# Attention scores of a decoder layer in two passes over 128 rows, with fillers dealt out anew

**Profile.** How to read it: one execution, slowest core, us unless ns; L and a number is a source line. 1 busy time by engine, 2 the same in 40 slices (tenths; PEclk the granted TensorE clock), 3 DMA queues, 4 the chain that set the end, 5 groups by cost and what they waited for, 6 DMA issues and landing times.

```text
span 1130.3 us, 15634 instructions
## 1 busy us (share of the span) xinstructions
PE 1106.8 (98%) x6057; PEld 948.1 (84%) x6065; DVE 769.8 (68%) x1074; ACT 543.2 (48%) x870; POOL 2.7 (0%) x6
## 2 busy tenths in 40 slices
PE   8999999999999999999999999999999999999996
PEld 6888899988998788877777778788898899889985
DVE  6876378745878778678765556667774588637863
ACT  6554155533653456567654443425452355415541
POOL 0000000000000000000000000000000000000000
PEclk9999999999999999999999999999999999999997
DMA  8223233333324212111121113422233323323222
GB/s 288 94 75 112 74 113 112 113 93 93 103 71 126 75 39 75 57 56 47 38 67 65 52 54 97 143 93 94 96 103 101 104 84 112 96 92 112 93 57 75
DMA packets 34440, 102.99 MB, mean 91 GB/s; under 512 B 4160, under 2 KB 7616, under 8 KB 34368
## 3 DMA queue, kind: packets, MB, share of 16 engines
q1 hardware_dynamic: 34368, 102.01, 28.3%
HBM read 99.90 MB, written 2.10 MB: 90 GB/s over the span
## 4 chain that ended last, share of the span: by engine, by line
PE 88%; DVE 4%; ACT 3%; issue 2%; SPq 1%; DMA 1%; POOL 0%; POOLq 0%; DVEq 0%; ACTq 0%
PE acc_pair L1209 25%; PE acc_pair L1211 25%; PE acc_pair L1210 25%; PE pair_bank L1209 2%; PE pair_bank L1211 2%; PE pair_bank L1210 2%; PE bank L1209 1%; PE bank L1211 1%; PE bank L1210 1%; ACT rope L648 1%; DVE w_lo L791 1%; ACT w_hi L489 1%; PE bank L1217 1%; PE bank L1219 1%; DMA w_raw<-in_w13a 1%
## 5 line engine op out<-in xcount | busy, mean ns | idle before, releaser
L1209 PE MATMUL acc_pair<-xg_hi,w_hi 128*128 128x512 f32 (+1 forms) x693 | 265.8, 384 | 1.7 <-DVE w_lo L1022 1.7
L1210 PE MATMUL acc_pair<-xg_lo,w_hi 128*128 128x512 f32 (+1 forms) x693 | 260.2, 375 | 0.0
L1211 PE MATMUL acc_pair<-xg_hi,w_lo 128*128 128x512 f32 (+1 forms) x693 | 259.4, 374 | 0.0
L489 ACT ACTIVATE w_hi<-w_raw 128x1024 fp32r<-128x1024 f32 (+3 forms) x159 | 154.4, 976 | 147.6 <-PE acc_pair L1211 147.3
L791 DVE TENSOR_TENSOR w_lo<-w_raw,w_hi 128x1024 fp32r<-128x1024 f32 (+3 forms) x159 | 178.6, 1126 | 42.9 <-ACT w_hi L489 37.5
L1211 PEld LDWEIGHTS acc_pair<-xg_hi,w_lo 128*128 128x128 f32 x693 | 130.7, 189 | 24.5
L1209 PEld LDWEIGHTS acc_pair<-xg_hi,w_hi 128*128 128x128 f32 x693 | 131.1, 189 | 23.9 <-issue 2.9
L1210 PEld LDWEIGHTS acc_pair<-xg_lo,w_hi 128*128 128x128 f32 x693 | 131.3, 189 | 20.3 <-issue 1.0
L1211 PE MATMUL acc_pair<-hid_hi,w_lo 128*128 128x512 f32 x352 | 138.8, 394 | 0.0
L1210 PE MATMUL acc_pair<-hid_lo,w_hi 128*128 128x512 f32 x352 | 138.2, 393 | 0.0
L1209 PE MATMUL acc_pair<-hid_hi,w_hi 128*128 128x512 f32 x352 | 136.9, 389 | 0.0
(11 more groups left out here) (223 smaller groups left out, 2072.7 us busy)
## 6 DMA issues: line engine op xcount, KB each, us to landing
w_raw<-in_w13b SPq DMA_DIRECT2D x44, 512.0 KB, 3.6
w_raw<-in_w13a SPq DMA_DIRECT2D x40, 512.0 KB, 3.6
w_raw<-in_wmix SPq DMA_DIRECT2D x22, 512.0 KB, 3.5
w_raw<-in_w2a SPq DMA_DIRECT2D x16, 512.0 KB, 3.5
w_raw<-in_w2b SPq DMA_DIRECT2D x16, 512.0 KB, 3.6
w_raw<-in_wgate SPq DMA_DIRECT2D x8, 512.0 KB, 3.5
w_raw<-in_wend SPq DMA_DIRECT2D x8, 512.0 KB, 3.4
w_raw<-in_wo SPq DMA_DIRECT2D x8, 512.0 KB, 3.4
```

The lines of the kernel that those rows point to most:

```text
L489: act.activation(w_hi[:, s, 0:width], w_raw[:, s, 0:width], ACT.Copy).then_inc(whi_done, 1)
L1209: pe.matmul(o, w_h, r_h, start=first, stop=False, skip_group_check=check)
L1210: pe.matmul(o, w_h, r_l, start=False, stop=False, skip_group_check=check)
L1211: return pe.matmul(o, w_l, r_h, start=False, stop=last, skip_group_check=check)
```

**Old kernel.**

- median of 3 runs: 1130.28 us (1128.93 to 1131.22)
- the profiled execution's own time: 1132.13 us, its span 1130.3 us
- TensorE (PE) busy: 1106.8 us, 98% of the span
- VectorE (DVE) busy: 769.8 us, 68%
- ScalarE (ACT) busy: 543.2 us, 48%
- PE idle, waiting, from 340 to 660 us: 5.7 us in all (by the view of waits; the longest 1.4 us, before the suffix step's matmul at L1416, for the rest made on DVE)
- granted TensorE clock, mean: 0.992

**Reference program.**

```python
h = rmsnorm(x, g_mix)
q_sb, k_sb, v_sb, q_dl, k_dl, v_dl, gate_pre = split(h @ w_in)
g_sb, g_dl = split(sigmoid(gate_pre + b_gate))
# stick-breaking, per head, 64 wide
z = (q @ k.T) * 64 ** -0.5
log_not = where(strict, log_sigmoid(-z), 0)
a = where(strict, exp(log_sigmoid(z) + between(log_not)), 0)   # between: sum over the keys in between
y_sb = merge(a @ v) @ w_sb_out
# dilated, three groups of distances per key head; rope on q and k
p_g = softmax(where(valid_g, q_g @ k.T * 64 ** -0.5, -inf))
y_dl = merge(groups weighted by their denominators) @ w_dil_out
x = x + (g_sb * y_sb + g_dl * y_dl) @ w_o
```

**Change tried.**

- Stacked queries, doubled keys. `sq2` and `dq2` hold for each head 128 rows: the rounded query on the head's 64 rows and its rest on the other 64. `sk2` and `dk2` hold the rounded key on both halves; `sk_lo` and `dk_lo` hold the key's rest on one half and zeros on the other. A product is then two matmuls over 128 rows (doubled keys with stacked queries, then the key's rest with the same) and no longer three over 64.
- The rounded parts and the rests of q and k are made per head, in two instructions of 64 rows each. The second copy of a key goes by a DMA from one half of the partitions to the other, issued by SyncE. GpSimd writes the zeros once.
- The rounding of the attention weights (`spA_hi` after the exponential) moves from DVE to ACT. "Weights" here are those of the stick-breaking attention.
- Keys stand ahead of queries in the order of the units; the fillers are dealt out anew (`SB_FILL`, one more half ahead of the first scores).
- In the dilated steps the additions (`dadd`) stand ahead of the first filler of a block.
- The buffers lie elsewhere; the gate that waits for the second dilated head's output is `GATE + 6` and no longer `END - 2`.

```diff
-MIX_ORDER = ([("q", 0, 0), ("k", 0, 0), ("v", 0, 0), ("q", 1, 0), ...
+MIX_ORDER = ([("k", 0, 0), ("q", 0, 0), ("v", 0, 0), ("k", 1, 0), ...
-SB_FILL = ((3, 1), (1, 1), (4, 1), (2, 2), (4, 1), (3, 1), (2, 2), (1, 1))
+SB_FILL = ((3, 1), (1, 1), (3, 2), (2, 2), (3, 2), (2, 2), (1, 2), (1, 1))
...
-    fill(4)
+    fill(5)
     s.append(("scores", 0))
...
     for n, (j, r) in enumerate(blocks):
+        s.append(("dadd", (j, r)))
         fill(DL_FILL[n] - 1)
...
-        s.append(("dadd", (j, r)))
         if n + 1 < len(blocks):
             s.append(("dscores", blocks[n + 1]))
...
+        def stacked(w, head):
+            what, pair, g = mix_kind(w)
+            if what == "q":
+                return sq2[:, pair % 2, head, :]
+            if what == "k":
+                return sk2[:, pair % 2, head, :]
+            return dq2[pair][:, head, g, :] if what == "rq" else dk2[pair][:, head, :]
...  SyncE, after the load of unit u
+                if u - 7 in KEYS:
+                    sp.wait_ge(op_hi_done, split_parts(u - 7 - MIX + 1))
+                    for head in (0, 1):
+                        key = stacked(u - 7, head).bitcast(F32)
+                        sp.dma_start(key[head_rows(head + 1), :], key[head_rows(head), :]).then_inc(twin_done, 16)
...  ScalarE, step "fin"
-                    act.activation(dst, src, ACT.Copy).then_inc(op_hi_done, 1)
+                    if what in ("v", "rv"):
+                        act.activation(dst, src, ACT.Copy).then_inc(op_hi_done, 1)
+                    else:
+                        for head in (0, 1):
+                            rows = head_rows(head)
+                            act.activation(stacked(w, head)[rows, :], src[rows, :], ACT.Copy).then_inc(op_hi_done, 1)
...  ScalarE, step "suffix", after its three exponentials
+                    for b in range(3):
+                        cols = slice(SB_AT[b], SB_AT[b] + SB_WIDTH[b])
+                        act.wait_ge(a_done, 3 * w + b + 1)
+                        act.activation(spA_hi[:, cols], ebuf[:, cols], ACT.Copy).then_inc(a_hi_done, 1)
...  VectorE, step "fin"
-                        dve.tensor_tensor(lo[:, pair % 2, :], src, hi[:, pair % 2, :].bitcast(F32),
-                                          ALU.subtract).then_inc(op_lo_done, 1)
+                        for head in (0, 1):
+                            rows, hi = head_rows(head), stacked(w, head)
+                            lo = hi[head_rows(head + 1), :] if what == "q" else sk_lo[rows, pair % 2, head, :]
+                            dve.tensor_tensor(lo, src[rows, :], hi[rows, :].bitcast(F32),
+                                              ALU.subtract).then_inc(op_lo_done, 1)
...  VectorE, step "suffix"
-                        dve.tensor_copy(spA_hi[:, cols], ebuf[:, cols]).then_inc(a_hi_done, 1)
...  TensorE, step "scores"
+                    pe.wait_ge(twin_done, 32 * (KEYS.index(MIX + MIX_ORDER.index(("k", hp, 0))) + 1))
+                    pe.wait_ge(zeros_done, 2)
...
-                            product(o, sk_hi[rows, hp % 2, ks], sk_lo[rows, hp % 2, ks],
-                                    sq_hi[rows, hp % 2, P * i:SEQ], sq_lo[rows, hp % 2, P * i:SEQ],
-                                    n == 0, False, True)
+                            pe.matmul(o, sk2[:, hp % 2, a, ks], sq2[:, hp % 2, a, P * i:SEQ], start=n == 0,
+                                      stop=False, skip_group_check=True)
+                            pe.matmul(o, sk_lo[:, hp % 2, a, ks], sq2[:, hp % 2, a, P * i:SEQ], start=False,
+                                      stop=False, skip_group_check=True)
...  TensorE, step "dscores"
-                    product(bank[0], dq_hi[jp][rows, 0, own], dq_lo[jp][rows, 0, own], dk_hi[jp][rows, :],
-                            dk_lo[jp][rows, :], True, False, True)
-                    for g in (1, 2):
-                        product(bank[1][:, (g - 1) * P:g * P], dq_hi[jp][rows, g, own], dq_lo[jp][rows, g, own],
-                                dk_hi[jp][rows, own], dk_lo[jp][rows, own], g == 1, False, True)
+                    for g in range(NG):
+                        o = bank[1][:, (g - 1) * P:g * P] if g else bank[0]
+                        keys = own if g else slice(0, SEQ)
+                        pe.matmul(o, dq2[jp][:, a, g, own], dk2[jp][:, a, keys], start=g < 2, stop=False,
+                                  skip_group_check=True)
+                        pe.matmul(o, dq2[jp][:, a, g, own], dk_lo[jp][:, a, keys], start=False, stop=False,
+                                  skip_group_check=True)
```

More of the change, by code:

```diff
@@ L51 @@
 PLAIN = (5, 4)
-MIX_ORDER = ([("q", 0, 0), ("k", 0, 0), ("v", 0, 0), ("q", 1, 0), ("k", 1, 0), ("v", 1, 0),
-              ("rk", 0, 0), ("q", 2, 0), ("k", 2, 0), ("v", 2, 0), ("rq", 0, 0), ("rq", 0, 1),
-              ("q", 3, 0), ("k", 3, 0), ("rq", 0, 2), ("v", 3, 0), ("rv", 0, 0)]
+MIX_ORDER = ([("k", 0, 0), ("q", 0, 0), ("v", 0, 0), ("k", 1, 0), ("q", 1, 0), ("v", 1, 0),
+              ("rk", 0, 0), ("k", 2, 0), ("q", 2, 0), ("v", 2, 0), ("rq", 0, 0), ("rq", 0, 1),
+              ("k", 3, 0), ("q", 3, 0), ("v", 3, 0), ("rq", 0, 2), ("rv", 0, 0)]
              + [("rk", 1, 0)] + [("rq", 1, g) for g in range(NG)] + [("rv", 1, 0)])
@@ L179, in through, with split_parts @@
     return max(MIX_ORDER.index(u) for u in units) + 1
+def split_parts(n):
+    return sum(1 if what in ("v", "rv") else 2 for what, _, _ in MIX_ORDER[:n])
+KEYS = [u for u in FINS if mix_kind(u)[0] in ("k", "rk")]
 ROPES = [u for u in FINS if mix_kind(u)[0] in ("rq", "rk")]
@@ L262, in build @@
                     sv = sb("sv", [P, 2, BLK, 2 * P], F32R, s)
[L263 to L266, removed]
+                    sq2 = sb("sq2", [P, 2, 2, SEQ], F32R, s)
+                    sk2 = sb("sk2", [P, 2, 2, SEQ], F32R, s)
+                    sk_lo = sb("sk_lo", [P, 2, 2, SEQ], F32R, s)
                 pT_hi = sb("pT_hi", [P, DIL, SEQ], F32R, att)
@@ L269, in build @@
                 prob = sb("prob", [P, 2, 6 * P], F32, att)
-                dq_hi = [None, None]
-                dq_lo, dk_hi, dk_lo, dv = ([None, None] for _ in range(4))
+                dq2, dk2, dk_lo, dv = ([None, None] for _ in range(4))
                 def dl_buffers(jp, where):
[L274 to L277, removed]
+                    dq2[jp] = sb(f"dq2_{jp}", [P, 2, NG, SEQ], F32R, where)
+                    dk2[jp] = sb(f"dk2_{jp}", [P, 2, SEQ], F32R, where)
+                    dk_lo[jp] = sb(f"dk_lo{jp}", [P, 2, SEQ], F32R, where)
                     dv[jp] = sb(f"dv{jp}", [P, DIL, 2 * P], F32R, where)
@@ L280, in build @@
                 with ExitStack() as s:
+                    unused_start = sb("unused_start", [P, 256], F32, s)
                     dl_buffers(0, s)
-                unused = sb("unused", [P, 5000], F32, att)
+                unused = sb("unused", [P, 3976], F32, att)
                 gsb_tiles = sb("gsb_tiles", [P, KD, SEQ], F32, att)
@@ L349, in build @@
         op_lo_done = sem("op_lo_done")
+        twin_done = sem("twin_done")
+        zeros_done = sem("zeros_done")
         z_done = sem("z_done")
@@ L459, in _ @@
             ffn(FFN_A, A["w13a"], A["w2a"], True)
[L460 to L464, removed]
+            for u in range(MIX, END):
+                if u < GATE:
+                    load(u, 0, A["wmix"][u - MIX])
+                else:
+                    c, n = GATE_COLS[(u - GATE) % 2]
+                    load(u, 0, A["wgate"][(u - GATE) // 2, :, c:c + n])
+                if u - 7 in KEYS:
[3 more added lines that the diff above has]
+                        sp.dma_start(key[head_rows(head + 1), :], key[head_rows(head), :]).then_inc(twin_done, 16)
             for u in range(END, WO):
@@ L665, in _ @@
                         act.wait_ge(raw_done, n + 1)
-                        dst = (sq_hi if what == "q" else sk_hi)[:, pair % 2, :]
                         src = raw[:, w % 2, :]
@@ L669, in _ @@
                         act.wait_ge(rope_step, 2 * (ROPES.index(w) + 1))
-                        dst = dq_hi[pair][:, g, :] if what == "rq" else dk_hi[pair][:]
                         src = roped[:]
@@ L675, in _ @@
                         src = acc[w % RING][:].rearrange("p (b a c) -> p b a c", b=BLK, a=2)
-                    if what == "q" or what == "k":
-                        if pair >= 2 and what == "q":
-                            act.wait_ge(z_done, 3 * (2 * pair - 2))
+                    if what == "k" and pair >= 2:
+                        act.wait_ge(z_done, 3 * (2 * pair - 2))
                     if what == "v" and pair >= 2:
@@ L777, in _ @@
         def _(pool):
+            pool.wait_ge(unit_done, chunk_base(FFN_A, len(CHUNKS) - 1) + 2 * CHUNKS[-1][1])
+            for head in (0, 1):
+                pool.memset(sk_lo[head_rows(head + 1), :, head, :].bitcast(F32), 0.0).then_inc(zeros_done, 1)
+            for jp in range(DL_PAIRS):
+                if jp:
```

(48 more changed lines are left out.)

**Effect.** The kernel now needs 0.78% more time.

The changed kernel takes 1139.30 us (median of 4, 1138.87 to 1139.89), the kernel before 1130.39 us (median of 4): the ratio is 1.0078, with a 95% interval of 1.0064 to 1.0092. The forecast was 1116 us.

A forecast was written before the change was run, and what follows sets the result against it. The prediction took TensorE to bound the mixing stage: 4.6 us from scores, 5.5 us from dscores and 8 us of excess save together 18 us, less 4 us of new waits, giving 1116 us, range 1107 to 1124 us.

The forecast's parts named there:

- what is removed from TensorE: Scores and dscores steps: dropped columns save 4.6 and 5.5 us, less excess 8 us; together 18 us.
- The term for the excess: Scores and dscores steps last 15.8 us beyond their matmul pace; with 128 rows everywhere about half, 8 us, should go.
- TensorE bounds the mixing stage: Mixing stage: TensorE hardly waits, so matmul time saved comes off the end if other engines deliver in time.
- 4 us allowed for new waits: Mixing stage: 4 us of new TensorE waits, with ScalarE busier and the softplus chain less covered.
- the added work: Mixing stage: ScalarE gains roundings and q, k copies, some 20 us; VectorE loses casts and gains as much in halved subtractions.
- near 80% busy: ScalarE's predicted busy share from 460 us on, after it takes the added roundings and copies.
- The feared cause: Suffix steps: shorter scores, fewer fillers ahead and ScalarE's added roundings leave the softplus chain less cover; 4 us allowed.
- The prediction's strongest way to a loss: Eight suffix and eight weighting steps each wait 1.3 us for ScalarE, row switches return nothing: 1141 us; slower given 0.08.

**Why the prediction was wrong.**

**Cause.** The two passes did free TensorE's time, 23 us of it, but TensorE then stood still for ScalarE and VectorE, and ran at half clock behind the longer waits. Two parts of the change lengthened the chain of those two engines. With the dilated additions put back the kernel took 1129.2 us instead of 1139.3, so their move cost 10.1 us. With, besides, each q and k unit rounded and subtracted by one instruction of 128 rows it took 1119.4 us, so the doubled instructions cost 9.8 us. That last kernel leaves out the stacked layout, so its scores are wrong and it only gives the price; it is 11 us faster than the 1130.5 us before. (The second price was measured with the additions put back; the other order wasn't tried.)

**Right: what is removed from TensorE.** The prediction counted 18 us: 10.1 us for the dropped passes and half of 15.8 us that the steps lasted beyond their columns. The trace after shows 1.40 us less in each of eight scores steps (one head's score matmuls with their masks) and 0.74 us in each of sixteen dscores steps (the same for the dilated attention), 23.0 us. The term for the excess was too small: 12.9 of the 15.8 us went.

**Wrong, the step that failed: "TensorE bounds the mixing stage", so that matmul time saved comes off the end, with 4 us allowed for new waits.** TensorE was 97% busy there, but that is an average. In the first dilated blocks, where the last units of the projection still pass through ScalarE and VectorE, a round of those two engines (from one block's exponential to the next's) took 8.6 us in the kernel before, and TensorE waited for it already, 1.08 and 0.47 us at two transposes:

```profile
545.29 0.66 PE L1456 MATMUL bank<-identf,prob 128*128 128x128 f32 x4 [1.08 <-ACT prob L736]
545.57 0.90 ACT L730 ACTIVATE prob<-pair_bank,stats 128x768 f32<-128x768 f32 x1 [0.34 <-DVE stats L1142]
...
553.90 0.66 PE L1456 MATMUL bank<-identf,prob 128*128 128x128 f32 x4 [0.47 <-ACT prob L736]
554.18 0.90 ACT L730 ACTIVATE prob<-pair_bank,stats 128x768 f32<-128x768 f32 x1 [0.33 <-DVE stats L1142]
```

Two fillers (12 matmuls of 512 columns each, dealt out between the steps), a dscores step and the transposes are 7 us of TensorE's work after the change; a round of 8.6 us cannot give that back. Idle time between 380 and 770 us grew by 18 us where 4 were allowed. The starts of the dilated exponentials in the profiled executions tell where the freed time came out and where it did not:

| us | TensorE's time freed | before | changed | additions put back | and single q, k instructions |
|---|---|---|---|---|---|
| start of the first exponential | 11.9 | 529.9 | 531.3 | 531.0 | 525.0 |
| the first five rounds | 3.7 | 40.2 | 52.4 | 44.8 | 39.7 |
| the ten rounds behind them | 7.4 | 83.7 | 76.7 | 75.1 | 76.4 |

(Freed is what the shortened steps up to there, or in these rounds, give by 1.40 and 0.74 us each.) In the last ten rounds TensorE was the limit, idle for 0.8 us in all before and 0.9 in the changed kernel, and the time freed came out nearly whole, even there. In the first five next to nothing came out even in the best of the three, and the changed kernel lost 12 us.

**Wrong: the added work was read as load, not as length.** The prediction had some 20 us more on ScalarE, which fits (563.7 us busy against 543.2), and concluded that it would be near 80% busy from 460 to 530 us; it was 72%. But a rounding of 64 rows lasts 630 ns, one of 128 rows 624 ns, and a subtraction 687 against 683 ns; in a round where one engine's rest waits for the other's rounding both stand one behind the other. The second pair adds 0.63 + 0.69 = 1.3 us a round: 9.8 us with doubled instructions, 8.6 us without. The Trainium skill, "VectorE: DVE Perf Modes", section "The TRN2 errata", counts a VectorE instruction's cost by the elements along the free dimension and gives 691 ns for a 512-element float32 addition; the trace agrees, 687 ns on 64 rows.

**Missed: the additions ahead of the filler.** The prediction gave this part no term. Every engine follows the one list of steps. Ahead of the filler, the scaling on ScalarE stands in front of the weight rounding and waits for VectorE's additions, so that work that ran side by side runs in a row: 11.6 us a round against 9.8 with the additions put back.

**Missed: the clock.** The prediction took all matmuls at full clock. Behind a wait of 4.5 us the granted clock was 0.54 from 484 to 488 us, where the kernel before held 1.00 from 460 to 530 us; over the stage that is worth up to 12 us. What the clock alone costs was not isolated by a run: in a round that the other engines bound, a slower matmul may only fill time in which TensorE would have waited.

**The feared cause was not it.** The prediction named fewer fillers and the attention weights' roundings on ScalarE as the risk. With the numbers of fillers put back alone the kernel was 4.3 us slower still, 1143.6 us; with the weight roundings back on VectorE (and single q and k roundings) it took 1119.9 against 1119.4 us. The waits do sit at the suffix steps (the sums over the keys in between), 10.4 us in three, but they look like symptoms of the chain: with the old fillers and the old place of one value unit they were gone, other waits stood in their place, and the time was 1140.6 us. The prediction's strongest way to a loss came to 1141 us, 2 us from the 1139.3 measured, and that is luck: it had waits of 1.3 us at sixteen steps and nothing back from the changes between 64 and 128 rows, where 12.9 us came back and the waits came at three suffix steps and in the first dilated rounds.

**What stays open.** Of the 23 us freed, 11 come out at the end once both parts are undone. In the profiled executions of that kernel and of the one before, TensorE is busy 20.6 us less and idle 5.3 us more; waits of 6.8 us at two suffix steps (1.4 before) and 2.5 us at the transposes (1.6 before) are left. Of the 11.9 us freed ahead of the dilated exponentials 4.9 come out. Which instruction ahead of the softplus would have to go to end those waits wasn't tried, and neither were the key copies, the zeros, the keys' place ahead of the queries and the moved gate by themselves, nor a layout that keeps single instructions and right scores.

**What to carry to other kernels.**

A busy share of 97% over a stage can hide rounds that a chain of two other engines bounds, and there saved work only buys idle time, as in the first five dilated rounds here: measure the length of a round of that chain (one instruction to its next instance) against the busy engine's work in the same round before counting a saving. Splitting the rounding and the subtraction by rows doubled their cost here (630 ns for 64 rows, 624 for 128), so a layout that needs such a split pays it in the chain, not only in the busy share. And where engines follow one list of steps, ask of every step moved forward what now waits behind it on both engines.

**What the runs showed of the hardware that was not expected.**

Score matmuls over 64 rows between matmuls over 128 rows cost more than their columns: the first started 0.31 us after the last filler matmul where the pace was 0.23, and a scores step of 1.95 us of columns lasted 2.98. Over 128 rows throughout, with the same masks between, the first starts 0.22 us after the filler and 1.38 us of columns last 1.58. The weight load of the first such matmul shows a part of it: over 64 rows the load starts together with its matmul, at 511.94 us, and over 128 rows together with the last filler matmul, 0.22 us ahead of its own (the first line is of the kernel before, the second of the changed one):

```profile
511.94 0.18 PEld L1209 LDWEIGHTS pair_bank<-sq_hi,sk_hi 64*128 64x128 f32 x1 [0.35 <-issue]
...
468.69 0.19 PEld L1439 LDWEIGHTS pair_bank<-sq,sk 128*128 128x128 f32 x1
```

The prediction put the excess down mostly to weight loads that do not overlap where 64-row and 128-row matmuls meet; for the step's first matmul these lines bear it out. How much of the 12.9 us is due to it, and how much to the tile's place or to there being fewer matmuls, wasn't isolated.
